# Where the bias and the masks join the scores: identity matmuls or VectorE adds

## The chip, the cores and the metric

The kernel runs on the 8 cores of one Trainium2 chip. Each core takes one eighth of the tokens and its own copies of the weights; the cores do not talk to each other. The metric is the device time of the slowest core in microseconds.

## The reference

One encoder layer over ten sequences of 8192 tokens with 1024 channels, float32 in and out. Two kinds of attention run side by side on the same normalised input, are gated, projected, merged and projected again:

```python
def neighbourhood_attention(q, k, v, rpb):          # 8 heads of 64, token grid with rows of 64
    ...                                             # a query sees 8 rows x 16 columns around it
    s = jnp.einsum('bwhd,biwjhd->bhwij', q_row, k_win, ...) * scale
    s = s + bias[None]                              # learned, by row and column distance
    p = jax.nn.softmax(s.reshape(B, H, GRID_W, kh * NA_KW), axis=-1)
    ...
    return jnp.einsum('bhwij,biwjhd->bwhd', p, v_win)

def sliding_window_attention(q, k, v, sink):        # 8 query heads, 2 key/value heads
    s = jnp.einsum('bnqkgd,bnskd->bnkgqs', qb, kb, ...) * scale
    s = s - slopes[:, :, None, None] * dist.astype(jnp.float32)
    s = jnp.where(valid[None, :, None, None], s, -jnp.inf)   # |t - s| <= 128
    ...                                             # softmax with a learned sink per head

def encoder_layer(...):
    h = rms_norm(x, g_pre) * (1 + scale) + shift    # scale, shift, gate from c @ w_ada
    qa, ka, va, za, qb, kb, vb, zb, ga, gb = split(h @ w_in)
    oa = neighbourhood_attention(qa, ka, va, rpb) * silu(za)
    ob = sliding_window_attention(qb, kb, vb, sink) * silu(zb)
    merged = sigmoid(ga) * (oa @ w_pa) + sigmoid(gb) * (ob @ w_pb)
    return x + gate * rms_norm(merged @ w_out, g_post)
```

What matters here is the term that is added to the scores ahead of the softmax: the learned bias and the window of the neighbourhood attention, the distance slopes and the window of the sliding one.

## The kernel before

A core has 80 tiles of 128 tokens, in 20 blocks of four (stage_B(k), line 511). The layout is that of scores transposed: keys on the partitions, queries along the free axis, so that the exponentials can be the stationary operand of the product with V. The sum of the softmax comes from a column of ones beside V.

For each block the kernel emits, in this order: the transposes and the input projections of the block after it (stage_T, line 374; stage_IP, line 392), its normalisation (stage_N), and then stage_B for the block itself. In stage_B come the gates ZA and ZB, the attention of the four tiles, eight steps "H" that make the merged features, and the output projection with the second norm. Weights come from HBM into a ring of three buffers, on SyncE's queue.

Each engine has its own in-order list of instructions, in the order in which the Python code emits them. The helper op (line 66) adds the waits: an instruction waits for the last writer of all that it reads or writes, and for the readers of what it writes. All instructions are recorded in one line of that helper, so that the profile gives line 88 for all of them, and groups are told apart by their tiles.

The attention of a tile has two phases, run_steps("na", ...) and run_steps("sw", ...) (lines 632 and 635). The first goes over the key tiles at distances -2 to 2 (a sixth one in the first and the last tile of 2048 tokens), the second over -1 to 1. Each key tile is one "pair": two PSUM banks of 512 score columns, four heads each. emit_st_pair (line 532) takes the next two of the four banks in STR (line 186: ST0, ST1, MM0, MM1). It first writes the table (bias and masks, bf16) into each bank with a matmul against the identity idb, start=True; then the score matmuls add to it, eight of 128 columns for "na", two of 512 for "sw"; then ScalarE takes the exponential of each bank into one of five buffers PT (NPT, line 24). emit_pv (line 566) multiplies the exponentials of one bank with V, four matmuls of 65 columns into OB0 or OB1. run_steps (line 604) holds the last two banks back: TensorE gets the scores of pair j+1 ahead of the PV of pair j.

After a phase finalize (line 580) divides by the sums: on VectorE a reciprocal (for "sw" the sink is added first) and a multiply for each of OB0 and OB1, on GpSimd the product with the gate. Between the phases emit_tr (line 623) transposes the attention output of the tile before, and VectorE copies it into oT.

The tables TN and TS are made once. In the two first and the two last tiles of each 2048 tokens some of them are blended on VectorE with a flag for the sequence's border (na_tables, line 469, and sw_tables, line 494), into one of four buffers TNB, before the phase is emitted. These are the "blended tiles": two in each of ten blocks.

Of the kernel before, what the change touches and what calls it, by code (L numbers as in the profile page):

```python
# [9 lines left out]
ALU = mybir.AluOpType  # L10
# [55 lines left out]
def op(eng, fn, reads=(), writes=(), sem=None, inc=1, waw=True):  # L66
    for b in reads:
        if b.w is not None:
            eng.wait(b.w)
    for b in writes:  # L70
        if b.w is not None and waw:
            eng.wait(b.w)
        for s, v in b.r.values():
            eng.wait((s, v))
    s = sem if sem is not None else eng.sem
    s.v += inc
    ev = (s, s.v)
    eng.prog.append(("i", fn, s.h, inc))
    for b in reads:
        b.r[id(s)] = ev  # L80
    for b in writes:
        b.w = ev
        b.r = {}
    return ev


def I(meth, *a, **kw):
    return lambda e: getattr(e, meth)(*a, **kw)  # L88


def build(n_tb, debug=False):
# [30 lines left out]
    def sb(name, shape, dt=F32):  # L122
        return es.enter_context(nc.sbuf_tensor(name, list(shape), dt))
# [4 lines left out]
    def mksem(name):  # L128
        return Sem(es.enter_context(nc.semaphore(name)))

    PE = Eng("pe", mksem("s_pe"), False)
    ACT = Eng("act", mksem("s_act"), True)
    DVE = Eng("dve", mksem("s_dve"), True)
# [10 lines left out]
    QA = sb("QA", [128, 2, 4, 512], BF16)  # L144
    VA = sb("VA", [128, RING, 8, 65], BF16)
    KB = sb("KB", [128, RING, 128], BF16)
    QB = sb("QB", [128, 2, 4, 512], BF16)
# [18 lines left out]
    idb = sb("idb", [128, 128], BF16)  # L166
# [14 lines left out]
    def bf(name):  # L181
        if name not in B:
            B[name] = Buf(name)
        return B[name]
# [79 lines left out]
    for blk in range(8):  # L264
# [3 lines left out]
        for j2 in range(2):  # L268
            fc = blk * 2 + j2
            bank, bb = OB[fc % 2], bf("OB%d" % (fc % 2))  # L270
            for kc in range(8):
                op(PE, I("matmul", bank[:, 0:8], lhsT=wv[:, kc, j2 * 128:(j2 + 1) * 128], rhs=siluT[:, kc, :],
                         start=(kc == 0), stop=(kc == 7)), wtb + [bf("siluT")], [bb])
            op(DVE, I("tensor_copy", out=adaT[:, fc, :], in_=bank[:, 0:8]), [], [bb, bf("adaT")])
    op(DVE, I("tensor_tensor", out=adaT[:], in0=adaT[:], in1=gpb[:, 8:24].unsqueeze(2).broadcast_to([128, 16, 8]),
              op=ALU.add), [bf("gpb1")], [bf("adaT")])
# [3 lines left out]
              in1=gpb[:, 0:8].unsqueeze(2).broadcast_to([128, 8, 8]), op=ALU.mult), [bf("adaT"), bf("gpb0")], [bf("mod")])  # L280
    op(DVE, I("tensor_copy", out=mod[:, 1, :, :], in_=adaT[:, 0:8, :]), [bf("adaT")], [bf("mod")])
    for half in range(2):
        bank, bb = MM[half], bf("MM%d" % half)
        for k2 in range(2):
# [3 lines left out]
            for kk in range(4):  # L288
# [4 lines left out]
                  in1=xs[0:8, 0, half * 512:(half + 1) * 512], op=ALU.add), [bf("xs0")], [bb, bf("xr0")])  # L293
# [39 lines left out]
    def mmbank():  # L333
        i = cnt["mm"] % 2
        cnt["mm"] += 1
        return MM[i], bf("MM%d" % i)

    def slot_of(tile):
        return (tile + 4) % RING
# [166 lines left out]
    def tbl_ap(ref, half):  # L506
        kind, idx = ref
        src = {"TN": TN, "TNB": TNB, "TS": TS}[kind]
        return src[:, idx, half * 512:(half + 1) * 512], bf(kind if kind != "TNB" else "TNB%d" % idx)

    def stage_B(k):
        hb = k % 2
# [4 lines left out]
        for zi, name in enumerate(("ZA", "ZB")):  # L517
            slot = ws_get(name)
            wb = bf("wbuf%d" % slot)
            for t in range(4):  # L520
                bank, bb = mmbank()
                for kc in range(8):
                    op(PE, I("matmul", bank[:, :], lhsT=hT[:, hb, kc, t * 128:(t + 1) * 128], rhs=wbuf[:, slot, kc, :],
                             start=(kc == 0), stop=(kc == 7)), [wb, hbuf], [bb])
# [4 lines left out]
        for t in range(4):  # L529
            i = 4 * k + t  # L530

            def emit_st_pair(kind, o, ref):
                ks = slot_of(i + o)
                banks = []
                for hf in range(2):
                    sti = cnt["st"] % 4
                    cnt["st"] += 1
                    banks.append(STR[sti])
                for hf in range(2):
                    bank, bb = banks[hf]  # L540
                    tap, tbuf = tbl_ap(ref, hf)
                    op(PE, I("matmul", bank[:, :], lhsT=idb[:], rhs=tap, start=True, stop=False, skip_group_check=True),
                       [bf("idb"), tbuf], [bb])
                if kind == "na":
                    for hh in range(4):
                        for hf in range(2):
                            bank, bb = banks[hf]
                            op(PE, I("matmul", bank[:, hh * 128:(hh + 1) * 128], lhsT=KA[hf * 64:(hf + 1) * 64, ks, hh, :],
                                     rhs=QA[hf * 64:(hf + 1) * 64, hb, hh, t * 128:(t + 1) * 128], start=False, stop=(hh == 3),
                                     skip_group_check=True), [bf("KA%d" % ks), bf("QA%d" % hb)], [bb])  # L550
                else:
                    for hf in range(2):
                        bank, bb = banks[hf]
                        op(PE, I("matmul", bank[:, :], lhsT=KB[hf * 64:(hf + 1) * 64, ks, :],
                                 rhs=QB[hf * 64:(hf + 1) * 64, hb, :, t * 128:(t + 1) * 128], start=False, stop=True,
                                 skip_group_check=True), [bf("KB%d" % ks), bf("QB%d" % hb)], [bb])
                pis = []
                for hf in range(2):
                    bank, bb = banks[hf]
                    pi = cnt["pt"] % NPT  # L560
                    cnt["pt"] += 1
                    op(ACT, I("activation", out=PT[:, pi, :], in_=bank[:, :], func=AF.Exp), [], [bb, bf("PT%d" % pi)])
                    pis.append(pi)
                return pis
# [39 lines left out]
            def run_steps(kind, tables):  # L604
                n = 2 * len(tables)
                pend = []
                started = set()

                def flush_one():
                    pj, pst, ppi = pend.pop(0)  # L610
                    emit_pv(pst, ppi, pst[2] not in started, pj >= n - 2)
                    started.add(pst[2])
                for jo, (o, ref) in enumerate(tables):
                    pis = emit_st_pair(kind, o, ref)
                    for hf in range(2):
                        pend.append((2 * jo + hf, (kind, o, hf, ref), pis[hf]))
                    while len(pend) > 2:
                        flush_one()
                while pend:
                    flush_one()  # L620
                finalize(kind)
# [20 lines left out]
        for fc in range(8):  # L642
            sh = ws_get("H%d" % fc)
            whb = bf("wbuf%d" % sh)
            for gi in range(2):
                bank, bb = ST[gi], bf("ST%d" % gi)
                for kc in range(8):
                    op(PE, I("matmul", bank[:, :], lhsT=wbuf[:, sh, kc, gi * 128:(gi + 1) * 128], rhs=hT[:, hb, kc, :],
                             start=(kc == 0), stop=(kc == 7)), [whb, hbuf], [bb])
                op(ACT, I("activation", out=sg[:, gi, :], in_=bank[:, :], func=AF.Sigmoid), [], [bb, bf("sg%d" % gi)])  # L650
            for pi_ in range(2):
                bank, bb = MM[pi_], bf("MM%d" % pi_)
                for c in range(4):
                    op(PE, I("matmul", bank[:, :], lhsT=wbuf[:, sh, pi_ * 4 + c, 256:384], rhs=oT[:, pi_ * 4 + c, :],
                             start=(c == 0), stop=(c == 3)), [whb, bf("oT")], [bb])
# [12 lines left out]
        for t in range(4):  # L668
# [7 lines left out]
            for half in range(2):  # L676
                bank, bb = ybanks[t % 2][half]
                for kc in range(8):
                    op(PE, I("matmul", bank[:, :], lhsT=mT[:, kc, t * 128:(t + 1) * 128], rhs=wbuf[:, so[half], kc, :],
                             start=(kc == 0), stop=(kc == 7)), [bf("wbuf%d" % so[half]), bf("mT")], [bb])  # L680
# [3 lines left out]
                       in1=small[:, SY + 1:SY + 2], op=ALU.add), [], [smy])  # L684
# [3 lines left out]
                       in1=small[:, SM_MH:SM_MH + 1], op=ALU.pow), [smc], [smy])  # L688
            for half in range(2):
                bank, bb = ybanks[t % 2][half]  # L690
# [194 lines left out]
```

How the kernel before makes its waits and increments, by code:

```python
            def body(e):  # L769
                for item in engobj.prog:
                    if item[0] == "w":
                        e.wait_ge(item[1], item[2])
                    else:
                        item[1](e).then_inc(item[2], item[3])
```

## Time and profile before

| what | value |
|---|---|
| median of 3 runs | 4084.79 us (4082.47 to 4257.56) |
| span of the profiled execution, slowest core | 4097.4 us |
| spans of the 8 cores | 4069.6 to 4097.4 us |
| VectorE, ScalarE busy | 747.3 us, 1644.1 us |
| GpSimd busy | 878.5 us |
| mean granted clock of TensorE on that core | 0.908 of full speed |

All rows below are from the slowest core of that one execution. Its span is its own time; it lies 12.6 us above the median of the three timed runs. PE is TensorE, PEld its weight loads, DVE VectorE, ACT ScalarE, POOL GpSimd, SP SyncE. Names such as PT<-MM tell what an instruction writes and reads. In rows of events several instructions of one group stand in one row (x4), from the start of the first to the end of the last.

### The profile page before, as it was taken

To read this page: it belongs to the slowest core of one execution; us is meant where nothing else is said; L and a number is where in the kernel's file an instruction comes from. 1 tells how busy PE (TensorE), PEld (TensorE's weight loads), DVE (VectorE), ACT (ScalarE), POOL (GpSimd) and SP (SyncE) were. 2 spreads that over 40 slices of the span, in tenths; PEclk is the share of its full clock that TensorE was granted. 3 is DMA by queue.
4 is the path that set the end of the run, shared out by engine and by line. 5 is a ranking of instruction groups with operands and counts; after the bars stand their busy time and mean duration, and the time that the engine had idled before them with its cause. 6 is when DMAs were issued, how large, how long until landed. Compare 5 with 4: busy or idle time off the path is not lost.

```text
span 4097.4 us, 63724 instructions; the slowest of 8 cores (4069.6 to 4097.4 us)
## 1 busy us (share of the span) xinstructions
PE 3252.3 (79%) x21764; PEld 1520.5 (37%) x21764; DVE 747.3 (18%) x1615; ACT 1644.1 (40%) x2885; POOL 878.5 (21%) x1183
## 2 busy tenths in 40 slices
PE   5516888887888888788888888888888788888876
PEld 5203333343333433333333433333343343333332
DVE  0011212112121212122111212121211222121221
ACT  0214353534343443535253443435352534343341
POOL 1210212121212222121212122222212131212222
PEclk9768999999999999989999999899999999998987
DMA  8694234151515243342515142424325151524223
GB/s 140 157 174 111 95 117 150 62 188 40 185 50 178 75 137 108 104 137 80 163 57 187 55 172 67 150 78 134 128 84 168 44 195 46 180 68 142 83 88 100
DMA packets 304153, 479.00 MB, mean 117 GB/s; under 512 B 44232, under 2 KB 247240, under 8 KB 282848
## 3 DMA queue, kind: packets, MB, share of 16 engines
q1 hardware_dynamic: 226976, 331.79, 25.9%
q0 software_dynamic: 64768, 99.10, 9.6%
q10 hardware_dynamic: 12096, 44.05, 3.2%
q8 instruction: 183, 3.00, 0.3%
q14 instruction: 130, 1.06, 0.1%
HBM read 448.12 MB, written 57.18 MB: 123 GB/s over the span
## 4 chain that ended last, share of the span: by engine, by line
PE 66%; ACT 10%; issue 9%; POOL 5%; DMA 5%; DVE 4%; ACTq 0%; DVEq 0%; POOLq 0%; SPq 0%
PE MM L88 34%; PE ST L88 24%; PE OB L88 7%; ACT hT L88 3%; ACT PT L88 3%; ACT junk L88 3%; POOL small L88 2%; POOL xr L88 2%; PE TR L88 1%; DMA xr<-rpbx 1%; DVE t L88 1%; DMA xr<-w_ada 1%; DVE small L88 1%; DVE m L88 1%; POOL mT L88 1%
## 5 line engine op out<-in xcount | busy, mean ns | idle before, releaser
L88 PE MATMUL ST<-hT,wbuf 128*128 128x512 bf16 x2560 | 621.0, 399 | 0.0
L88 PE MATMUL MM<-hT,wbuf 128*128 128x512 bf16 (+1 forms) x2160 | 512.7, 404 | 65.7 <-ACT hT L88 63.7
L88 PE MATMUL MM<-wbuf,hT 128*128 128x512 bf16 (+1 forms) x2624 | 490.5, 349 | 73.7 <-ACT sz L88 71.6
L88 POOL TENSOR_TENSOR oab<-otmp,sz 128x256 bf16<-128x256 f32 x320 | 214.8, 671 | 1290.2 <-PE ST L88 698.6
L88 ACT ACTIVATE PT<-MM 128x512 bf16<-128x512 f32 x650 | 353.3, 597 | 204.3 <-PE MM L88 153.3
L88 ACT ACTIVATE PT<-ST 128x512 bf16<-128x512 f32 x650 | 353.2, 597 | 199.5 <-PE ST L88 151.9
L88 ACT ACTIVATE sg<-ST 128x512 bf16<-128x512 f32 x320 | 190.7, 597 | 578.1 <-PE ST L88 569.6
L88 PEld LDWEIGHTS ST<-hT,wbuf 128*128 128x128 bf16 x2560 | 260.4, 102 | 329.4 <-issue 67.5
L88 POOL TENSOR_TENSOR mT<-m 128x512 bf16<-128x512 f32 x160 | 202.3, 1264 | 730.7 <-DVE m L88 730.7
L88 PEld LDWEIGHTS MM<-wbuf,hT 128*128 128x128 bf16 x2624 | 233.1, 100 | 327.0 <-issue 120.4
L88 PEld LDWEIGHTS MM<-hT,wbuf 128*128 128x128 bf16 x2160 | 222.3, 104 | 349.8 <-issue 138.9
L88 DVE TENSOR_TENSOR m<-MM,sg 128x512 f32<-128x512 f32 x320 | 220.6, 691 | 654.5 <-PE MM L88 619.7
L88 PE MATMUL MM<-oT,wbuf 128*128 128x512 bf16 x1280 | 305.5, 382 | 0.0
L88 PE MATMUL OB<-VA,PT 128*128 128x65 bf16 x3280 | 213.7, 198 | 109.8 <-ACT PT L88 98.0
L88 POOL TENSOR_TENSOR xr<-xr,t 128x1024 f32<-128x1024 f32 x80 | 187.5, 2343 | 348.1 <-DMA xr<-xe 307.4
L88 PE MATMUL ST<-wbuf,mT 128*128 128x512 bf16 x640 | 188.4, 461 | 79.7 <-DVE t L88 79.7
L88 PEld LDWEIGHTS OB<-VA,PT 128*128 128x128 bf16 x3280 | 145.5, 99 | 179.3 <-issue 151.9
L88 PE MATMUL TR<-idb,xn 128*128 128x128 bf16 x672 | 53.7, 230 | 179.9 <-ACT hT L88 99.7
L88 PE MATMUL MM<-wbuf,mT 128*128 128x512 bf16 x640 | 153.0, 394 | 51.9 <-POOL mT L88 51.7
L88 PE MATMUL OB<-VB,PT 128*128 128x65 bf16 x1920 | 125.4, 195 | 84.4 <-ACT PT L88 73.5
L88 DVE RECIPROCAL small<-OB 128x4 f32<-128x4 f32 x160 | 28.3, 177 | 898.4 <-PE OB L88 898.4
L88 PEld LDWEIGHTS MM<-oT,wbuf 128*128 128x128 bf16 x1280 | 125.9, 98 | 153.3 <-issue 9.8
(88 smaller groups left out, 2999.5 us busy)
## 6 DMA issues: line engine op xcount, KB each, us to landing
wbuf<-win_bf SPq DMA_DIRECT2D x164, 1024.0 KB, 5.3
wbuf<-win_bf SPq DMA_DIRECT2D x160, 768.0 KB, 5.1
xs<-xe ACTq DMA_DIRECT2D x84, 512.0 KB, 6.6
xr<-xe POOLq DMA_DIRECT2D x80, 512.0 KB, 5.7
y<-xr POOLq DMA_DIRECT2D x80, 512.0 KB, 3.7
wbuf<-win_bf SPq DMA_DIRECT2D x22, 512.0 KB, 5.5
xs<-w_ada SPq DMA_DIRECT2D x8, 1024.0 KB, 6.6
win_bf<-w_in POOLq DMA_DIRECT2D x5, 1024.0 KB, 32.1
```

What stands on the lines that cost most here:

```text
L88: return lambda e: getattr(e, meth)(*a, **kw)
```

## The change

The two identity matmuls of each pair go. The first score matmul of a bank opens the accumulation itself (start=True), and between the scores and the exponential VectorE adds the table, read from SBUF as bf16, to the bank in place. The order in which the rest is emitted, the banks and the buffers stay as they are. The add is queued on VectorE at the place where the exponential is queued on ScalarE: after the score matmuls of its pair, before the PV matmuls of the pair before it.

```diff
--- before.py
+++ after.py
@@ -536,29 +536,26 @@
                     sti = cnt["st"] % 4
                     cnt["st"] += 1
                     banks.append(STR[sti])
-                for hf in range(2):
-                    bank, bb = banks[hf]
-                    tap, tbuf = tbl_ap(ref, hf)
-                    op(PE, I("matmul", bank[:, :], lhsT=idb[:], rhs=tap, start=True, stop=False, skip_group_check=True),
-                       [bf("idb"), tbuf], [bb])
                 if kind == "na":
                     for hh in range(4):
                         for hf in range(2):
                             bank, bb = banks[hf]
                             op(PE, I("matmul", bank[:, hh * 128:(hh + 1) * 128], lhsT=KA[hf * 64:(hf + 1) * 64, ks, hh, :],
-                                     rhs=QA[hf * 64:(hf + 1) * 64, hb, hh, t * 128:(t + 1) * 128], start=False, stop=(hh == 3),
+                                     rhs=QA[hf * 64:(hf + 1) * 64, hb, hh, t * 128:(t + 1) * 128], start=(hh == 0), stop=(hh == 3),
                                      skip_group_check=True), [bf("KA%d" % ks), bf("QA%d" % hb)], [bb])
                 else:
                     for hf in range(2):
                         bank, bb = banks[hf]
                         op(PE, I("matmul", bank[:, :], lhsT=KB[hf * 64:(hf + 1) * 64, ks, :],
-                                 rhs=QB[hf * 64:(hf + 1) * 64, hb, :, t * 128:(t + 1) * 128], start=False, stop=True,
+                                 rhs=QB[hf * 64:(hf + 1) * 64, hb, :, t * 128:(t + 1) * 128], start=True, stop=True,
                                  skip_group_check=True), [bf("KB%d" % ks), bf("QB%d" % hb)], [bb])
                 pis = []
                 for hf in range(2):
                     bank, bb = banks[hf]
                     pi = cnt["pt"] % NPT
                     cnt["pt"] += 1
+                    tap, tbuf = tbl_ap(ref, hf)
+                    op(DVE, I("tensor_tensor", out=bank[:, :], in0=bank[:, :], in1=tap, op=ALU.add), [tbuf], [bb])
                     op(ACT, I("activation", out=PT[:, pi, :], in_=bank[:, :], func=AF.Exp), [], [bb, bf("PT%d" % pi)])
                     pis.append(pi)
                 return pis
```

## Rows read from the trace of the kernel before

**Rows 1.** The page, part 1: busy us, share, instructions of each engine.

```profile
PE 3252.3 (79%) x21764; PEld 1520.5 (37%) x21764; DVE 747.3 (18%) x1615; ACT 1644.1 (40%) x2885; POOL 878.5 (21%) x1183
```

**Rows 2.** The page, part 4: shares of the chain that ended last, by engine.

```profile
PE 66%; ACT 10%; issue 9%; POOL 5%; DMA 5%; DVE 4%; ACTq 0%; DVEq 0%; POOLq 0%; SPq 0%
```

**Rows 3.** Groups by shape: line, engine, out<-in, count | busy us, mean ns | idle before.

```profile
L88 ACT ACTIVATE PT<-MM 128x512 bf16<-128x512 f32 x650 | 353.3, 597 | 204.3 <-PE MM L88 153.3 <-PE OB L88 47.1 <-PE ST L88 1.7
...
L88 DVE TENSOR_TENSOR m<-MM,sg 128x512 f32<-128x512 f32 x320 | 220.6, 691 | 654.5 <-PE MM L88 619.7 <-ACT sg L88 21.7 <-DVE m L88 0.2
...
L88 DVE SCALAR_TENSOR_TENSOR t<-MM,small,GG 128x512 f32<-128x512 f32 x80 | 60.0, 751 | 325.9 <-POOL small L88 272.6 <-ACT hT L88 41.1 <-ACT junk L88 8.2
...
L88 DVE TENSOR_TENSOR TNB<-TNB,lerp_tmp 128x1024 bf16<-128x1024 bf16 x20 | 13.9, 693 | 2.1
...
L88 DVE TENSOR_SCALAR lerp_tmp<-TN,small 128x1024 bf16<-128x1024 bf16 x20 | 11.6, 580 | 0.0
```

**Rows 4.** Three attention parts, tile PT: busy of PE, PEld, ACT; clock, DMA share, GB/s.

```profile
2082.00:2133.80 51.80, 16.41 (x256) 11.09 (x256) 33.89 (x64) 1.00 0.06 17
2448.70:2513.00 64.30, 17.46 (x264) 11.99 (x264) 35.18 (x66) 0.89 0.05 14
2644.30:2703.40 59.10, 17.66 (x264) 11.96 (x264) 35.10 (x66) 0.91 0.05 15
```

**Rows 5.** Events of one plain tile: start us, us, instructions, [idle before].

```profile
2101.85 0.28 PE L88 MATMUL OB<-VA,PT 128*128 128x65 bf16 x4 [0.58 <-ACT PT L88]
2102.25 0.18 DVE L88 RECIPROCAL small<-OB 128x4 f32<-128x4 f32 x1 [5.33 <-PE OB L88]
...
2102.34 0.28 PE L88 MATMUL OB<-VA,PT 128*128 128x65 bf16 x4 [0.21 <-ACT PT L88]
...
2102.61 0.42 DVE L88 TENSOR_TENSOR otmp<-OB,small 128x256 f32<-128x256 f32 x1 [0.17 <-DVE small L88]
...
2102.95 0.17 DVE L88 RECIPROCAL small<-OB 128x4 f32<-128x4 f32 x1
...
2103.64 0.68 DVE L88 COPY oT<-TR 128x1024 bf16<-128x1024 bf16 x1
...
2107.72 0.28 PE L88 MATMUL OB<-VB,PT 128*128 128x65 bf16 x4 [0.21 <-ACT PT L88]
...
2107.84 0.60 PE L88 MATMUL MM<-TN,idb 128*128 128x512 bf16 x2
...
2108.37 0.40 PE L88 MATMUL MM<-QA,KA 64*128 64x128 bf16 x8
...
2108.95 1.08 ACT L88 ACTIVATE PT<-MM 128x512 bf16<-128x512 f32 x2 [1.37 <-PE MM L88]
2109.20 0.42 DVE L88 TENSOR_TENSOR otmp<-OB,small 128x256 f32<-128x256 f32 x1 [0.17 <-DVE small L88]
...
2109.81 0.28 PE L88 MATMUL OB<-VA,PT 128*128 128x65 bf16 x4 [0.17 <-DVE otmp L88]
```

**Rows 6.** Events of a blended tile, at the lower clock.

```profile
2659.61 1.08 ACT L88 ACTIVATE PT<-ST 128x512 bf16<-128x512 f32 x2 [1.05 <-PE ST L88]
...
2660.36 0.86 PE L88 MATMUL OB<-VB,PT 128*128 128x65 bf16 x8 [0.33 <-ACT PT L88]
...
2666.17 0.61 PE L88 MATMUL ST<-QA,KA 64*128 64x128 bf16 x8
```

**Rows 7.** Busy us of PE, PEld, DVE, ACT, POOL by stretch; PEclk.

```profile
2095.00:2108.00 13.00, 10.68 (x139) 5.29 (x137) 3.25 (x12) 8.47 (x16) 2.67 (x4) 1.00 0.01 3
2653.00:2657.00 4.00, 2.09 (x16) 0.71 (x15) 1.72 (x5) 0.81 (x3) 1.33 (x2) 0.99 0.00 0
2657.00:2667.00 10.00, 7.02 (x56) 2.90 (x55) 3.73 (x10) 3.80 (x9) 1.38 (x2) 0.50 0.01 2
```

**Rows 8.** Instructions on the tile TNB over the span: PE, PEld, DVE busy.

```profile
0.00:4097.00 4097.00, 49.05 (x140) 9.82 (x140) 50.51 (x90) 0.91 0.39 117
```

## Prediction

> **What bounds the kernel now.** I read the busy times first: TensorE is busy 79% of the span, VectorE 18% [rows 1], so the change seems to move work from a full engine to an empty one. Averages over stages do not decide that, so next comes the chain of waits: TensorE 66%, VectorE 4% [rows 2]. The groups by shape give the prices of single instructions [rows 3]. What the change is worth is decided in the attention part of a block, so I cut that out: from the first score matmul to the last PV matmul it takes 51.8 us in a block without blended tables, 64.3 and 59.1 us in the two kinds with them [rows 4] (64 and 66 exponentials show that each stretch holds all four tiles). Last I read the events of one tile, for what an add between score and exponential would have to wait for [rows 5], and a stretch in which the same work ran at the lower clock [rows 6].
>
> **What the change removes.** Per pair of banks TensorE loses two identity matmuls and their weight loads: 0.53 us from the start of the tables (2107.84) to that of the scores (2108.37) [rows 5]. There are 650 pairs (1,300 exponentials, half of them in the group shown) [rows 3], so 345 us of TensorE's time. That would be the gain if nothing else became late.
>
> **What it adds.** 1,300 VectorE adds of 128x512. No row adds into PSUM, so I bound the price. Nearest is the product of a bank with an SBUF tile, 0.69 us; the three-operand form that reads PSUM takes 0.75; from below, an SBUF-only bf16 add of twice the width takes 0.69, so 0.35 for 512 [rows 3]. I take 0.69, the row with the same places of its inputs, and keep 0.35 and 0.75. Two adds in a row: the second reciprocal starts 0.08 us before the multiply in front of it ends [rows 5], so a pair of adds takes 0.69 + 0.61 = 1.30 us.
>
> **Where the adds stand.** Not beside the chain but in it: scores, add, exponential, PV. TensorE's order is scores of pair j+1, PV of pair j, scores of pair j+2, and four banks hold two pairs. Scores j+2 are queued behind PV j, PV j waits for its exponential, and that now waits on ScalarE for the add. One round, from the scores of a pair to those of the pair after next, carries two pairs and cannot be shorter than its links. VectorE's own work in it is four adds, 2.4 us; the links are longer.
>
> Their length hangs on TensorE's clock. In a plain tile it is at the upper level: 1.00, with TensorE busy for 10.68 of 13 us. In a tile with blended tables, in which TensorE was busy for only 2.09 of 4 us, the granted clock was 0.99 and then 0.50 over the next 10 us, though TensorE was busy for 7.02 of them [rows 7]. After the change TensorE has only scores and PV to do and then waits, in every round of every tile, so I take the lower level (1.2 GHz) for the whole attention part. The Trainium skill ("TensorE: Matmul & The Clock Gate", section "A second HAM failure mode: psum-queue depth-cycling") says as much: short pauses between groups of matmuls that cycle through PSUM banks can bring the clock down. The trace agrees, with the 0.50 of that blended tile.
>
> A round at the lower level, from rows 5 and 6: scores 0.61; TensorE to VectorE 0.12 (2102.13 to 2102.25); two adds 1.30; VectorE to ScalarE has no row: VectorE to itself is 0.17 (idle before the multiply), TensorE to ScalarE 0.18 (2108.77 to 2108.95), I take 0.18 and keep 0.10 to 0.25; exponential 0.60; ScalarE to TensorE is 0.26 at the upper clock (2109.55 to 2109.81) and 0.15 at the lower (2660.21 to 2660.36), I take 0.20; the four PV matmuls of the second bank 0.24, twice the 0.12 at the upper clock (2107.72 to 2107.84). **Sum 3.25 us for two pairs** [rows 5, 6].
>
> At the end of a phase (five pairs of kind "na", then three of "sw") nothing overlaps: adds 1.30, then 0.18, 0.60, 0.20, and 0.40 until the last PV has drained (0.28 at the upper clock, and 0.12): 2.68 us. Then comes a wait that did not exist: the first adds of the next phase are queued on VectorE behind finalize. From the end of the last "na" PV (2102.62) to the end of the oT copy (2104.32) that is 1.70 us; from the end of the last "sw" PV (2108.00) to the end of the second multiply (2109.62) 1.62 us [rows 5]. Before, table matmuls, score matmuls and the first exponentials ran beside this.
>
> A tile is two rounds and one, two phase ends and the first wait: 3 x 3.25 + 2 x 2.68 + 1.70 = 16.81 us. A block is 0.73 to its first add, four tiles and three waits of 1.62: 0.73 + 67.24 + 4.86 = 72.8 us, against 51.8: **+21.0 us, times 20 blocks +420.**
>
> Blended tiles stand in five blocks of each kind. Before, they cost 5 x (64.3 - 51.8) + 5 x (59.1 - 51.8) = 99 us, part of it the lower clock already [rows 4, 7]. After, all blends of a phase are queued ahead of its first add: 50.5 us of VectorE for the tables [rows 8] and 11.6 for the lerps [rows 3]. Of this the five tiles at the start of a block, a quarter of the blended ones, hide their 16 under the ZA and ZB projections; 46 are left, and 10 extra pairs (650 less 80 x 8) at 1.6 us: 62. **-37.** The other stages keep their instructions, and no add is queued among them. No transfer is issued, moved or passed on any queue, SyncE's and GpSimd's included. For a gain elsewhere from TensorE's lower activity I have no row and count nothing.
>
> Sum: +383. The profiled execution has a span of 4097.4 us, 0.3% above the median of the runs, 4084.79; on the median that gives 4468, told as **4465 us.**
>
> **Rivals.**
> (1) As forecast: 4465. Chance 0.68.
> (2) The clock stays at 2.4 GHz. For it: plain tiles hold 1.00. Against: the 0.50 of rows 7, and that TensorE would wait for more than half of each round. Scores 0.40, ScalarE to TensorE 0.25, PV 0.12: round 2.97, phase end 2.61 (PV 0.28), tile 15.83, block 68.7, so 16.9 x 20 - 38 = +300: 4385. Chance 0.14. The Trainium skill has a sentence for this one as well: the same page's section "HAM oscillation — how this bites in real kernels" ties the fall to long pauses for a transfer, and there are none such in a tile; no row here shows that a long pause is needed.
> (3) The add is dearer: 0.75, and adds that write banks do not overlap, 1.50 a pair: +0.20 in the five places of a tile, +80: 4545. For it: the three-operand row. Against: the 0.69 of the product [rows 3]. Chance 0.11.
> (4) Not slower: VectorE never runs dry. The work of neighbouring pairs overlaps so well that VectorE's queue is the only limit: 16 adds x 0.61, and the 3.25 us that it does in 13 us now [rows 7], are 13.0 us a tile, as long as a tile takes now (51.8 / 4). With the -37 that gives about 4050. It decides from the point where the links of a round are shorter than its four adds, 2.4 us. Against: only two pairs fit the banks, and the links come to 3.25; they would have to shrink by a quarter. Adds at 0.35 would do most of that (0.62 a pair, so -0.68 x 5 x 80 = -272: 4193, or 4113 with the clock up). The Trainium skill ("VectorE: DVE Perf Modes", section "Why PSUM operands drop a tier") speaks against those: an operand in PSUM takes a two-tensor bf16 operation from two elements a cycle to one; the 0.69 of the product agrees. Chance 0.05.
> Left is 0.02 for anything faster than that.
>
> **How the numbers follow.** A change under about 2% (82 us) could hardly be told from none here. Cases 1 to 3 are all slower by more than that: 0.93. Case 4 lies within it: 0.05. Faster: 0.02; a gain of 82 us would need tiles under 12 us, and VectorE's own work is 13. The range takes in case 2 with the 0.10 end of the hand-over to ScalarE (-0.08 x 5 x 80 = -32) and some 20 for PV hand-overs that come earlier: 4330. On the other side it takes case 3 and the 0.25 end (+28): 4573, told as 4580.
>
> **What would show it.** Right: a plain block's attention part near 73 us; a granted clock near 0.50 in it; adds near 0.69 us; exponentials that wait for VectorE; PV matmuls that wait for exponentials far longer than before; a stop of some 1.7 us on ScalarE at each change of phase; the other stages as long as before. Wrong: a clock near 1.00 there (case 2), adds well off 0.69 (case 3, or the lower end), a VectorE without idle time in the attention part (case 4). A block part of 73 us made of other links than these would be right by luck.

## The result and the profile after

The changed kernel takes 4438.4 us against 4082.5 to 4085.9 us before: **1.087 times as long (95% interval 1.0835 to 1.0898)**. The forecast was 4465 us. Times and ratios here are of executions in which no die ran at a reduced clock; a program on all cores has such executions now and then, whatever the kernel, and they are left out on both sides. The profiled execution has a span of 4437.0 us, against 4097.4.

First the page: busy times, TensorE's granted clock in 40 slices (under it the same row of the kernel before), and the shares of the chain that ended last.

```profile
PE 3165.0 (71%) x20464; PEld 1605.0 (36%) x20464; DVE 1557.1 (35%) x2915; ACT 1719.4 (39%) x2885; POOL 878.4 (20%) x1183
...
PEclk9757869696868778686969687877868696968767
PEclk9768999999999999989999999899999999998987
...
PE 53%; ACT 15%; DVE 12%; issue 10%; POOL 5%; DMA 4%; ACTq 1%; DVEq 1%; POOLq 0%; SPq 0%
```

Against [rows 1, 2]: VectorE has doubled its busy time and three times its share of the chain, TensorE has lost 87 us. Its clock now falls to 0.6 or 0.7 in slices that read 0.8 and 0.9 before.

Then the attention parts, the same three kinds as in [rows 4], instructions on PT alone, and under them all engines in the first, the plain one (busy us of PE, PEld, DVE, ACT, POOL; PEclk; DMA share, GB/s):

```profile
2436.40:2510.00 73.60, 23.31 (x256) 15.51 (x256) 37.66 (x64) 0.52 0.04 12
2639.40:2720.40 81.00, 23.65 (x264) 15.90 (x264) 39.08 (x66) 0.53 0.04 11
2023.90:2100.70 76.80, 23.52 (x264) 15.74 (x264) 38.53 (x66) 0.54 0.04 12
```

```profile
2436.40:2510.00 73.60, 41.52 (x469) 26.03 (x468) 50.85 (x104) 39.54 (x66) 9.35 (x14) 0.52 0.04 12
```

A plain block takes 73.6 instead of 51.8 us, the blended ones 81.0 and 76.8 instead of 64.3 and 59.1. The granted clock is 0.52 to 0.54 in all of them, where it was 1.00 in the plain one. No engine is full in 73.6 us: VectorE has 50.9, TensorE 41.5, ScalarE 39.5.

The groups of the exponentials and of one of the six kinds of adds, by form (count | busy us, mean ns | idle before it and who ended it), then who waited for whom (total us, times, longest), on TensorE (the second row is the kernel before) and on ScalarE:

```profile
L88 ACT ACTIVATE PT<-MM 128x512 bf16<-128x512 f32 x650 | 384.2, 597 | 380.6 <-DVE MM L88 309.5 <-PE ST L88 63.7 <-PE OB L88 4.0
...
L88 DVE TENSOR_TENSOR MM<-MM,TN 128x512 f32<-128x512 f32 x400 | 259.0, 693 | 411.0 <-PE ST L88 284.6 <-PE MM L88 120.5 <-PE OB L88 5.8
```

```profile
PE OB L88 <- ACT PT L88: 655.0, 779, 5.4
PE OB L88 <- ACT PT L88: 171.6, 475, 1.3
```

```profile
ACT PT L88 <- DVE MM L88: 309.5, 154, 6.0
ACT PT L88 <- DVE ST L88: 288.1, 150, 3.3
```

The add costs 0.693 us. Exponentials now wait for adds, for 598 us in all, and PV matmuls wait 655 us for exponentials, against 172 before.

One tile of the plain block, from the adds of the third "na" pair to the first adds of the next tile (start us, us, what, [idle before]):

```profile
2459.93 1.30 DVE L88 TENSOR_TENSOR MM<-MM,TN 128x512 f32<-128x512 f32 x2 [0.88 <-PE MM L88]
...
2460.84 1.19 ACT L88 ACTIVATE PT<-MM 128x512 bf16<-128x512 f32 x2 [0.98 <-PE ST L88]
2461.14 1.28 DVE L88 TENSOR_TENSOR ST<-ST,TN 128x512 f32<-128x512 f32 x2
...
2462.18 0.38 PE L88 MATMUL OB<-VA,PT 128*128 128x65 bf16 x4 [0.22 <-ACT PT L88]
...
2462.49 0.61 PE L88 MATMUL MM<-QA,KA 64*128 64x128 bf16 x8
...
2463.20 1.30 DVE L88 TENSOR_TENSOR MM<-MM,TN 128x512 f32<-128x512 f32 x2 [0.78 <-PE MM L88]
...
2465.44 0.38 PE L88 MATMUL OB<-VA,PT 128*128 128x65 bf16 x4 [0.22 <-ACT PT L88]
...
2466.38 0.42 DVE L88 TENSOR_TENSOR otmp<-OB,small 128x256 f32<-128x256 f32 x1 [0.17 <-DVE small L88]
...
2466.78 0.69 DVE L88 COPY oT<-TR 128x1024 bf16<-128x1024 bf16 x1
...
2467.39 1.29 DVE L88 TENSOR_TENSOR ST<-ST,TS 128x512 f32<-128x512 f32 x2
2468.28 1.19 ACT L88 ACTIVATE PT<-ST 128x512 bf16<-128x512 f32 x2 [2.98 <-DVE ST L88]
...
2470.75 1.30 DVE L88 TENSOR_TENSOR ST<-ST,TS 128x512 f32<-128x512 f32 x2 [0.88 <-PE ST L88]
...
2472.99 0.38 PE L88 MATMUL OB<-VB,PT 128*128 128x65 bf16 x4 [0.22 <-ACT PT L88]
...
2474.44 0.42 DVE L88 TENSOR_TENSOR otmp<-OB,small 128x256 f32<-128x256 f32 x1 [0.17 <-DVE small L88]
2474.78 0.69 DVE L88 TENSOR_TENSOR MM<-MM,TN 128x512 f32<-128x512 f32 x1
```

The reader is to follow one round: adds at 2459.93, their exponentials at 2460.84, the PV of the second bank at 2462.18, the scores that were queued behind it at 2462.49, and the next adds on this pair of banks at 2463.20, 3.27 us later and two pairs further. Then the end of the phase: the last PV ends at 2465.82, but the first "sw" adds start at 2467.39, directly behind multiply and oT copy.

### The profile page after: what moved, and what is told of

Same layout as the page of the kernel before. It is cut to its first block, busy times and chain, and to the rows that moved or that the text cites. A ratio compares the mean times of both kernels' runs of the same rounds, so it can differ in the third digit from the quotient of the medians.

```text
span 4437.0 us, 64944 instructions; the slowest of 8 cores (4424.9 to 4437.0 us)
## 1 busy us (share of the span) xinstructions
PE 3165.0 (71%) x20464; PEld 1605.0 (36%) x20464; DVE 1557.1 (35%) x2915; ACT 1719.4 (39%) x2885; POOL 878.4 (20%) x1183
## 4 chain that ended last, share of the span: by engine, by line
PE 53%; ACT 15%; DVE 12%; issue 10%; POOL 5%; DMA 4%; ACTq 1%; DVEq 1%; POOLq 0%; SPq 0%
PE MM L88 28%; PE ST L88 18%; ACT PT L88 8%; PE OB L88 6%; DVE MM L88 3%; ACT hT L88 3%; DVE ST L88 3%; ACT junk L88 2%; POOL small L88 2%; DMA xs<-w_ada 2%; POOL xr L88 1%; DVE otmp L88 1%; DVE small L88 1%; DMA xr<-rpbx 1%; DVE t L88 1%
## 5 line engine op out<-in xcount | busy, mean ns | idle before, releaser
L88 PE MATMUL OB<-VA,PT 128*128 128x65 bf16 x3280 | 295.3, 236 | 416.4 <-ACT PT L88 408.0
L88 ACT ACTIVATE PT<-MM 128x512 bf16<-128x512 f32 x650 | 384.2, 597 | 380.6 <-DVE MM L88 309.5
L88 ACT ACTIVATE PT<-ST 128x512 bf16<-128x512 f32 x650 | 385.2, 598 | 299.7 <-DVE ST L88 288.1
L88 DVE TENSOR_TENSOR MM<-MM,TN 128x512 f32<-128x512 f32 x400 | 259.0, 693 | 411.0 <-PE ST L88 284.6
L88 PEld LDWEIGHTS OB<-VA,PT 128*128 128x128 bf16 x3280 | 197.0, 118 | 535.9 <-issue 529.0
L88 PE MATMUL OB<-VB,PT 128*128 128x65 bf16 x1920 | 172.7, 237 | 260.4 <-ACT PT L88 247.0
L88 PEld LDWEIGHTS OB<-VB,PT 128*128 128x128 bf16 x1920 | 115.9, 119 | 398.6 <-issue 397.8
L88 DVE TENSOR_TENSOR ST<-ST,TS 128x512 f32<-128x512 f32 x300 | 193.8, 692 | 68.6 <-PE ST L88 68.4
L88 DVE TENSOR_TENSOR ST<-ST,TN 128x512 f32<-128x512 f32 x300 | 193.0, 689 | 8.5 <-PE OB L88 4.7
```

## The experiments

Each kernel but the last is the changed one with further edits; the attention parts quoted are those of plain blocks, on one core. Where a sum over all 20 attention parts is given, each is cut from its first score matmul to its last PV matmul; in the changed kernel the sum is 1522 us, in the kernel before 1139 us.

**e1_fill: keep TensorE active while it waits.**

```diff
+                for _f in range(3):
+                    op(PE, I("matmul", OB[hf][:, 260:512], lhsT=idb[:], rhs=TN[:, 0, 0:252], start=False, stop=False, ...
                 for hh in range(4):          # emit_pv
```

> The changed kernel, with three matmuls of 252 columns that nobody reads ahead of each group of four PV matmuls, into columns of OB that nothing else uses. They keep TensorE active while it waits for the exponentials. Theory (links of the chain, lengthened by the lower clock): the granted clock in the attention part goes from about 0.5 to about 1.0, a round of two pairs from 3.27 to about 2.97 us, a plain block's attention part from 73 to about 67 us, the time from 4438 to about 4320 us. Rival (the clock is a side effect, the adds alone are the price): clock up but 4438 us or more, for the fillers' own time.

Measured: ratio to the kernel before 1.0864 (1.0838 to 1.0890), the same as the change, where about 4320 us were expected. Two plain blocks of this one execution:

```profile
790.70:860.00 69.30, 49.41 (x660) 32.49 (x660) 50.99 (x103) 39.55 (x66) 9.36 (x14) 0.98 0.05 13
2227.70:2303.60 75.90, 56.65 (x661) 38.23 (x660) 51.00 (x103) 39.35 (x66) 9.35 (x14) 0.84 0.04 12
```

At 0.98 the block took 69.3 us, at 0.84 it took 75.9: the fillers pay where the clock is up and are in the way where it is down. Of the ten plain blocks of this core three are at 0.98, and six at 0.84 to 0.86. The run as a whole decides nothing, so the next one was built to hold the clock in every block.

**e5_fill_phase: the same, with twelve fillers ahead of the first PV group of a phase.**

```diff
-                for _f in range(3):
+                for _f in range(12 if (first and hf == 0) else 3):
```

> As e1_fill, with twelve instead of three idle matmuls ahead of the first PV group of each phase, so that the long waits at the phase ends are filled too and the clock should not fall into the state in which the fillers themselves become the bound. In e1_fill the blocks at a mean granted clock of 0.98 had attention parts of 68.9 us, those at 0.84 of 75.6. Theory (the lower clock lengthens the TensorE links): 0.95 or more everywhere in the attention part, about 68.7 us in every plain block against 73, about 4350 us. Rival (no part of the loss is the clock): about 4440 us again, with the clock up.

Measured: 1.0674 (1.0649 to 1.0699), 4351 to 4362 us. The clock is at 1.00:

```profile
2385.00:2453.50 68.50, 56.59 (x733) 38.63 (x732) 51.01 (x104) 39.55 (x66) 9.37 (x14) 1.00 0.05 13
```

68.5 us against 73.6: **the lower clock costs 5.1 us a plain block.** Blended blocks, at clocks of 0.93 to 0.98, became 2.6 us shorter on average. Over the 20 blocks that is 76 us (1522 to 1446), and the time fell by 77 to 88 of the 353 us. That is what the clock gave back net of the fillers, which take TensorE's time themselves; without them it might be more, and no run shows how much. VectorE still has 51.0 us of work in the block. Of the 21.8 us that a plain block lost by the change, 16.7 are there at the upper clock too: three quarters.

**e2_half_add: adds over half of the columns.**

```diff
-  out=bank[:, :], in0=bank[:, :], in1=tap
+  out=bank[:, 0:256], in0=bank[:, 0:256], in1=tap[:, 0:256]
```

> The changed kernel, each add over 256 of the 512 columns (half of the bias and masks is left out). The add should take about 0.42 instead of 0.69 us. Theory (the add is a link of a chain with two pairs in flight): both adds of a bank pair shorten by 0.53 us together, of which ScalarE's spacing of two exponentials gives 0.15 back, so 0.38 in five places of a tile: 7.6 us a block, about 4290 us. Rival (VectorE's queue is the limit): 16 x 0.27 us a tile, about 4100 us. Rival (only the lower clock and the new waits at the phase ends count): above 4400 us.

Measured: 1.0543 (1.0525 to 1.0561), 4305 to 4310 us. The group of adds that stands above, and a plain block:

```profile
L88 DVE TENSOR_TENSOR MM<-MM,TN 128x256 f32<-128x256 f32 x400 | 152.7, 427 | 481.9 <-PE ST L88 287.6 <-PE MM L88 188.0 <-PE OB L88 6.1
```

```profile
2371.20:2437.60 66.40, 40.63 (x468) 25.73 (x468) 33.88 (x103) 35.77 (x66) 9.34 (x14) 0.52 0.05 13
```

The add fell by 0.266 us, the block by 7.2 us: five places in each of four tiles with 0.36 each, as for a link whose two adds a pair shorten by 0.53 and that gives some of it back to ScalarE's spacing. Had VectorE's queue been the limit, it would have been 16 x 0.266 x 4 = 17 us.

**e3_off_chain: the adds, but nobody waits for them.** Bias and masks are left out of the scores.

```diff
-  op(DVE, I("tensor_tensor", out=bank[:, :], in0=bank[:, :], in1=tap, op=ALU.add), [tbuf], [bb])
+  op(DVE, I("tensor_tensor", out=scr[:, hf, :], in0=GG[:, 0:512], in1=tap, op=ALU.add), [tbuf, bf("GG")], ...)
```

> The changed kernel, with as many VectorE adds of 512 columns in the same places of its queue, but from an SBUF tile and the table into an SBUF scratch that nothing reads (bias and masks are left out of the scores). VectorE's load stays, the link between score and exponential goes. Theory: the attention part of a plain block falls to about 51 us, the length of VectorE's own queue, and the time to about 4000 us. Rival (VectorE's load is what costs): about 4438 us, unchanged.

Measured: 1.0107 (1.0082 to 1.0131), 4127 to 4131 us. One kind of PV and GpSimd's product by form, and a plain block:

```profile
L88 PE MATMUL OB<-VA,PT 128*128 128x65 bf16 x3280 | 282.0, 234 | 206.6 <-DVE small L88 89.4 <-ACT PT L88 70.3 <-DVE otmp L88 34.5
...
L88 POOL TENSOR_TENSOR oab<-otmp,sz 128x256 bf16<-128x256 f32 x320 | 230.9, 722 | 1314.9 <-DVE small L88 809.5 <-PE ST L88 441.5 <-DVE otmp L88 23.4
```

```profile
2282.70:2338.30 55.60, 39.78 (x467) 25.24 (x467) 44.12 (x89) 35.52 (x66) 10.37 (x14) 0.55 0.06 16
```

310 us go with the link, while VectorE is busy for 1577.6 us of the run, against 1557.1 with the change: the load is not what costs. (The attention parts fell by 369 us in sum, 1522 to 1153; some 60 came back in other stages.) But 55.6 us are more than the 51 expected. VectorE is not the limit either, with 44.1 of them (adds that wait for no scores partly ran ahead of the cut): finalize stands behind the scratch adds, and PV of the next phase, which needs the OB banks, waits for finalize (89.4 us and 34.5 us in this group). So the forecast of this run missed a wait that the changed kernel does not have.

**e4_six_banks_add: three pairs in flight.**

```diff
-NPT = 5
+NPT = 7
...
+    STR += [(TR[0].bitcast(F32), bf("TR0")), (TR[1].bitcast(F32), bf("TR1"))]
...
-                    sti = cnt["st"] % 4
+                    sti = cnt["st"] % 6          # and cnt["st"] = 0 at the start of each phase
...
-                    while len(pend) > 2:
+                    while len(pend) > 4:
```

> The changed kernel with three pairs in flight: the two transpose banks join the four score banks during attention, two pairs are held back instead of one, and PT has seven buffers instead of five. Adds and tables as in the changed kernel. Theory (two pairs in four banks limit the round, VectorE has idle time in it): VectorE is busy for most of the attention part, a plain block's takes about 60 instead of 73 us, about 4190 us. Rival (price and clock of the links cannot be overlapped further): about 4438 us.

Measured: 1.0235 (1.0216 to 1.0254), 4177 to 4189 us. A plain block:

```profile
2306.80:2367.50 60.70, 40.06 (x465) 25.41 (x465) 49.44 (x102) 39.02 (x66) 9.34 (x14) 0.55 0.05 14
```

12.9 us a block less, with the same adds, at the same lower clock (0.55). VectorE is busy for 49.4 of 60.7 us, against 50.9 of 73.6: what limited the changed kernel were two pairs in flight, in four banks. (Banks and PT buffers were raised together; no run raises one alone.)

**e10_six_banks_add_fill: that, with the clock raised** by two fillers ahead of each PV group.

```diff
+                for _f in range(2):
+                    op(PE, I("matmul", OB[hf][:, 260:512], lhsT=idb[:], rhs=TN[:, 0, 0:252], ...
```

> As e4_six_banks_add (adds on VectorE, three pairs in flight), with two idle matmuls of 252 columns ahead of each group of four PV matmuls. Theory: with three pairs VectorE's queue is the limit, so the higher clock gives nearly nothing: about 60 us for a plain block as in e4_six_banks_add, 4150 to 4180 us. Rival (the clock costs what it costs with two pairs, 5 us a block): about 4080 us.

Measured: 1.0288 (1.0271 to 1.0306), 4199 to 4202 us, a little above the 4150 to 4180 expected. Two plain blocks:

```profile
2314.20:2376.40 62.20, 46.54 (x595) 29.86 (x595) 49.77 (x103) 39.28 (x66) 9.35 (x14) 0.87 0.05 15
2125.00:2185.60 60.60, 45.37 (x597) 27.56 (x596) 49.56 (x103) 38.83 (x66) 9.36 (x14) 0.92 0.05 15
```

60.6 us at a clock of 0.92, 62.2 at 0.87, 60.7 without fillers at 0.55. With three pairs in flight the clock buys nothing, and the fillers even cost a little. That fits a limit in VectorE's queue, which is argued and not isolated: VectorE still has no work in 11 of the 60.6 us.

**e6_no_add: neither adds nor tables** (bias and masks are left out).

```diff
-  op(DVE, I("tensor_tensor", out=bank[:, :], in0=bank[:, :], in1=tap, op=ALU.add), [tbuf], [bb])
```

> Neither adds nor table matmuls (bias and masks are left out; the blends on VectorE stay). It gives the attention part without the disputed work. Theory: removing the table matmuls would have been a gain by itself: a plain block of 42 us at the upper and 50 us at the lower clock, against 51.8 before, so 3820 to 3980 us; the chain would be scores, exponential, PV. By this the adds cost the whole distance from there to 4438 us, more than the 353 us by which the change is slower. Rival (the table matmuls were hidden under ScalarE's exponentials anyway): 4040 us or more.

Measured: 3954 and 3967 us; the ratio has no interval (the kernel before ran at 4078 to 4084 on that chip). A plain block:

```profile
2189.40:2240.80 51.40, 40.43 (x469) 25.81 (x468) 11.02 (x39) 35.66 (x66) 9.35 (x14) 0.53 0.06 17
```

51.4 us: as long as the kernel before, although the table matmuls are gone and nothing has come in their place. Nearly all that this run gains lies in the ten blended blocks, which take 51.8 us on average where they took 61.7, and around the cut; plain blocks gain 0.9 us each. The clock is 0.53.

**e9_no_add_fill: the same with the clock held** by one filler ahead of each PV group.

```diff
-  op(DVE, I("tensor_tensor", out=bank[:, :], in0=bank[:, :], in1=tap, op=ALU.add), [tbuf], [bb])
+                for _f in range(1):
+                    op(PE, I("matmul", OB[hf][:, 260:512], lhsT=idb[:], rhs=TN[:, 0, 0:252], ...
```

> As e6_no_add (neither adds nor tables, bias and masks left out), with one idle matmul of 252 columns ahead of each group of four PV matmuls, to hold the clock up. e6_no_add took 51.0 us for the attention part of a plain block, at the lower clock, as long as the kernel before. Theory (the time freed on TensorE is lost to its clock): about 42 us at the upper clock, 9 us less in each of 20 blocks, about 3780 us. Rival (without tables the chain through ScalarE is 51 us long anyway): about 3950 us.

Measured: 0.9390 (0.9375 to 0.9406), 3833 to 3835 us. A plain block, on core 0:

```profile
2132.40:2176.80 44.40, 35.38 (x533) 22.38 (x532) 10.98 (x39) 34.81 (x66) 9.37 (x14) 1.00 0.07 20
```

44.4 us at 1.00 against 51.4 at 0.53: 7 of the 9 us expected. Against the 51.8 of before the missing matmuls are worth 7.4 us in this block, and only if something holds the clock. Over the ten plain blocks of this core (clocks of 0.93 to 1.00) the mean is 45.1 us against 52.2 before, over the ten blended ones 45.9 against 61.7, since nobody waits for a blended table: 70 and 158 us. With some 23 us that lay ahead of the cut before (see "The sum" below) these come to 251; the whole run gained 249 (4082 to 3833).

**e8_light_end: finalize without its multiplies** (the attention result is left out).

```diff
-  op(DVE, I("tensor_tensor", out=tv, in0=ov[:, :, 0:64], in1=rd..., op=ALU.mult), ...)
-  op(POOL, I("tensor_tensor", out=dst, in0=tv, in1=zz, op=ALU.mult), ...)
+  op(POOL, I("tensor_tensor", out=dst, in0=zz, in1=rd.unsqueeze(2).broadcast_to([128, 4, 64]), op=ALU.mult), ...)
```

> The changed kernel without the two multiplies of finalize on VectorE (the attention result is left out: GpSimd multiplies the gate with the reciprocals instead, so that the order of the waits stays). Theory: the first adds of a phase stand behind finalize, but next to that the path through TensorE (transposes and scores at the lower clock) ends almost as late; from 'sw' to 'na' about 0.8 us go, from 'na' to 'sw' about 0.15: 3 us a block, about 4380 us. Rival (the whole stop of 1.4 to 1.6 us at each phase end is VectorE's queue): up to 10 us a block, about 4240 us. Rival (these waits are hidden): 4438 us.

Measured: 1.0746 (1.0714 to 1.0777), 4382 to 4388 us, 53 us less than the change. The two phase ends:

```profile
2432.87 0.38 PE L88 MATMUL OB<-VB,PT 128*128 128x65 bf16 x4 [0.22 <-ACT PT L88]
...
2433.18 0.61 PE L88 MATMUL MM<-QA,KA 64*128 64x128 bf16 x8
...
2433.89 1.30 DVE L88 TENSOR_TENSOR MM<-MM,TN 128x512 f32<-128x512 f32 x2
...
2442.78 0.38 PE L88 MATMUL OB<-VA,PT 128*128 128x65 bf16 x4 [0.22 <-ACT PT L88]
...
2442.97 1.04 PE L88 MATMUL TR<-idb,oab 128*128 128x128 bf16 x8
...
2443.94 0.61 PE L88 MATMUL ST<-QB,KB 64*128 64x512 bf16 x2
...
2444.11 0.69 DVE L88 COPY oT<-TR 128x1024 bf16<-128x1024 bf16 x1 [0.53 <-PE TR L88]
...
2444.72 1.29 DVE L88 TENSOR_TENSOR ST<-ST,TS 128x512 f32<-128x512 f32 x2
```

From "sw" to "na" the first adds start 0.64 us after the last PV has ended (2433.25 to 2433.89), right behind the score matmuls, instead of 1.41. From "na" to "sw" it is 1.56 instead of 1.57: here the transposes and scores on TensorE, and the oT copy that waits for them, end as late as finalize did. So the queue behind finalize costs 0.8 us at one of the two ends and nothing at the other.

**e7_six_banks_tables: the kernel before with the six banks,** and the edits of e4_six_banks_add.

```diff
-                    sti = cnt["st"] % 4
+                    sti = cnt["st"] % 6
```

> The kernel before, tables by identity matmul, with the six banks, three pairs in flight and seven PT buffers of e4_six_banks_add. Theory (two pairs in four banks leave TensorE waiting for exponentials in the kernel before as well): a plain block of about 45 instead of 51.8 us at the upper clock, about 3950 us, faster than both. Rival (TensorE or ScalarE is already full there): about 4085 us.

Measured: **0.9619 (0.9600 to 0.9638), 3921 to 3931 us: faster than both kernels.** A plain block:

```profile
2177.10:2222.50 45.40, 39.62 (x523) 20.35 (x530) 11.03 (x39) 33.97 (x66) 9.38 (x14) 1.00 0.07 19
```

45.4 us instead of 51.8, TensorE busy for 39.6 of them at a clock of 1.00. The depth that the adds needed helps the table matmuls too, and TensorE stays the engine with most to do. In sum the attention parts fell by 125 us (1139 to 1013), of the 157 that the time fell by. The edit also starts each phase in the ST banks, so that the first tables no longer wait for a gate's bank; the stretch from the first table to the first scores shrinks from 1.36 to 0.53 us in 15 blocks.

## Why the prediction was right

**The price of the add** was 0.69, from the product's row; it is 0.693, and the next one starts 0.60 later. Reading and writing a bank cost here what reading one did (0.693 and 0.691). A bf16 add in SBUF does 1024 columns in the 0.69 us that this one takes for 512 [rows 3]. The Trainium skill's page "VectorE: DVE Perf Modes" gives the rule that the prediction draws on in its table (section "The perf-mode tier table (the rule you actually need)"): a two-tensor operation does two elements a cycle in bf16 from SBUF, and one with an operand in PSUM. The 0.693 agrees. The section that the prediction names for it says less.

**The clock.** Forecast at the lower level from a blended tile [rows 7], with 0.68 against 0.14: it is 0.52 in plain blocks. Case 2 priced a block at the upper clock at 68.7 us; e5_fill_phase made it 68.5, with the fillers' own time in it. Case 2 was right in its price and wrong in its clock. Long pauses are not needed for the fall: the longest pause of TensorE in the plain block is 2.70 us, in that of e6_no_add 1.90 us, at its start, and none behind it is over 0.75 us; yet the clock stayed at 1.2 GHz for 54.6 us on end there, with TensorE busy for 43.4 of them:

```profile
2192.20:2246.80 54.60, 43.43 (x464) 26.93 (x465) 12.81 (x44) 33.68 (x64) 10.68 (x16) 0.50 0.04 12
```

The section of the Trainium skill's page "TensorE: Matmul & The Clock Gate" on cycling through PSUM banks ("A second HAM failure mode: psum-queue depth-cycling") agrees in so far as short pauses go with a fall; it tells of a clock that swings between the two levels, and in this stretch it did not swing back. Why one idle matmul ahead of each PV group (e9_no_add_fill) holds the upper level is not shown.

**The round** was 3.25 us; it is 3.27 for "na" and 3.36 for "sw" (2467.39 to 2470.75). VectorE to ScalarE, without a row before, was taken as 0.18: the exponential of a first add starts 0.20 to 0.22 after the add's end (2460.84 less 2459.93 and 0.69). Two smaller terms were off in opposite directions: ScalarE to TensorE is 0.15 where 0.20 was taken (2460.84 and 1.19 to 2462.18), and from the PV of the second bank to the scores behind it 0.31 where 0.24 was taken. So the 3.25 is closer than its parts. The phase end, 2.68, is 2.62 (2463.20 to 2465.82). That two pairs in four banks make the round, and not VectorE's load, is shown by e4_six_banks_add, e3_off_chain and e2_half_add; case 4 (VectorE never dry) was wrong for this depth; with six banks VectorE is busy for 49.4 of 60.7 us, and still not all the time.

**The waits behind finalize** were 1.70 and 1.62, and are 1.57 and 1.41. As a cause the step was half right: e8_light_end shows that at the "na" end TensorE's own transposes and scores take as long at the lower clock, so only the "sw" end is VectorE's queue. The sign of "a stop of some 1.7 us on ScalarE" was told wrongly: 1.70 was counted from the last PV to the adds, and ScalarE itself stops for longer, for 2.98 us (row at 2468.28).

**The sum.** The plain block above was forecast at 72.8 us and takes 73.6. All 20 attention parts, before and after, cut alike from the first score matmul to the last PV matmul:

```profile
sum 1138.95, PE 891.44 PEld 433.50 DVE 261.71 ACT 718.28 POOL 188.08; mean PE 44.57 PEld 21.68 DVE 13.09 ACT 35.91 POOL 9.40
sum 1522.18, PE 831.75 PEld 522.35 DVE 1072.59 ACT 803.38 POOL 187.86; mean PE 41.59 PEld 26.12 DVE 53.63 ACT 40.17 POOL 9.39
```

That is +383 us, and +383 was forecast. Part of this agreement is luck, as two terms miss by 5 us in opposite directions: plain blocks went from 52.2 to 73.4 us on average, +425 over 20 blocks where +420 was forecast, and blended blocks cost 96 us more than plain ones before and 54 after, -42 where -37 was forecast. What failed is the statement that the rest keeps its length. The cut began with the first score matmul, and before the change the first pair's tables lay ahead of it:

```profile
2080.66 0.38 PE L88 MATMUL MM<-TN,idb 128*128 128x512 bf16 x1
2081.71 0.38 PE L88 MATMUL MM<-TN,idb 128*128 128x512 bf16 x1 [0.68 <-ACT sz L88]
2082.02 0.40 PE L88 MATMUL MM<-QA,KA 64*128 64x128 bf16 x8
```

From the first table to the first scores it was 1.36 us in 15 blocks and 0.53 in the five whose first tile is blended, 23 us in all, and these had been counted as other stages. After the change the cut begins right behind the gates, and the wait for ScalarE lies inside it. So 383 less 23 is 360; the timed runs grew by 354 us, and the forecast stood 27 us above the measured time, nearly all of it this step. (The profiled spans grew by 340 only, because that of the kernel before lies 12.6 us above the median of its timed runs.) No run isolates the last 6 us; they are 0.15% of the time.

## What to carry to other kernels

Work taken from a busy engine can cost more than it saves if its replacement becomes a link between engines: count the links of a round and the buffers in flight before the busy shares, here 3.27 us for two pairs against 2.49 us of VectorE (2459.93 to 2462.42). If the links are the limit, more pairs in flight help whichever engine does the work (e4: 255 us, e7: 157 us). And matmuls that look like waste may be what holds TensorE's clock: ask which level the stage keeps without them.

## What was not expected of the hardware

Removing the tables without putting anything in their place left the plain block at 51.4 us (e6_no_add) against 51.8 before: the fall from 1.00 to 0.53 took all of it back, and one idle matmul per PV group brought 7.0 us (e9_no_add_fill).

Adds from SBUF alone, in e3_off_chain, became slower while GpSimd multiplied with the gate. Two stretches of one tile, adds beside that product (2291.91 to 2293.65) and behind it (2294.4 to 2296.4):

```profile
L88 DVE TENSOR_TENSOR scr<-GG,TS 128x512 bf16<-128x512 f32 x2 | 2.0, 1050 | 0.0
L88 DVE TENSOR_TENSOR scr<-GG,TS 128x512 bf16<-128x512 f32 x4 | 2.5, 678 | 0.0
```

Over the whole trace the 1048 adds that no GpSimd instruction overlaps took 0.68 us on average, and the 184 beside that product 0.99 us; the product took 0.76 us where adds overlapped it and 0.67 elsewhere. In the changed kernel, where one input of the add lies in PSUM, an add beside the product takes 0.69 us like any other, and the product 0.67. The Trainium skill's page "SBUF — State Buffer" (section "Who interferes with whom") says that a VectorE instruction with two SBUF inputs and a GpSimd instruction that reads SBUF get in each other's way, and that one with a single SBUF input does not. Both traces agree.
